# The reciprocal roots of the residual's norms: from ScalarE and VectorE to GpSimd

## The chip, the cores and the metric

The kernel runs on one core of one Trainium2 chip. The metric is the device time of one execution in microseconds (us), lower is better. Times compared are medians of several runs. The profile was taken of one execution, whose own time and span are given below.

## The reference, cut to what matters

Two transformer-like blocks follow one another on a residual of 256 rows and 1024 columns, in float32. Each sub-layer first normalises the residual by its root mean square:

```python
def rmsnorm(x, g):
    xf = x.astype(jnp.float32)
    y = xf * lax.rsqrt(jnp.mean(xf * xf, axis=-1, keepdims=True) + EPS)
    return (y * g.astype(jnp.float32)).astype(x.dtype)
```

```python
h = h + 0.5 * swiglu(rmsnorm(h, g1), w_gate_up1, w_down1)            # ffn0
h = h + mixers(rmsnorm(h, g2)) @ w_mix_out                           # mix: short convolution and Mamba-2
h = h + memory_cross_attention(rmsnorm(h, g3), rmsnorm(mem, gm), ..) # xattn
h = h + 0.5 * swiglu(rmsnorm(h, g4), w_gate_up2, w_down2)            # ffn1
x = rmsnorm(h, final_norm)                                           # final
x = x + [delta_net(rms_norm(x)), memory_attention] @ w_out           # mix_a
x = x + swiglu_2(rms_norm(x))                                        # ffn2
kv = rms_norm(x, ln_kv) @ w_kv                                       # kv (and mix_b, the same norm)
x = x + [window_attention(rms_norm(x)), memory_attention] @ w_out
x = x + swiglu_2(rms_norm(x))                                        # ffn3
return rms_norm(x, ln_final)                                         # out
```

The comments give the names under which the kernel keeps these ten norms. Other norms (of the memory, inside the Mamba-2 and delta-net parts) exist and are not touched here.

## The kernel before, in words

Every weight streams through in 474 pieces of 128 x 1024 (512 KB). A piece lands in one of 10 slots `raw` by a DMA from SP's queue (L401). ScalarE casts it to the high part `w_hi` in one of 6 slots (L1155, `feed`), GpSimd subtracts to get the low part `w_lo`, which overwrites the slot of `raw` (L413, `lows`), and TensorE multiplies three times: high by high, low by high, high by low (L457 to L459, L487 to L489, L516 to L518). A slot of `w_hi` is free again when TensorE is done with the piece six before, a slot of `raw` after ten. In `after(q)` ScalarE feeds all pieces up to q + 6; such calls stand between ScalarE's other work in program order, and that order is written out by hand for every engine. Engines are tied together only by semaphores (`wait_ge`, `then_inc`); each engine executes strictly in its own order.

Stages of kind "pair" compute two weight columns' blocks for the two halves of 128 rows (s = 0 and s = 1) as half pairs of twelve matmuls, "row" stages produce transposed results, "acc" stages accumulate over the hidden dimension. In an FFN's first part, `ffn`, the results rotate over three banks; ScalarE applies Silu with the norm's scale (`gate`, L1220) and VectorE multiplies with the other half, again with the norm's scale (L1725), which frees the bank.

A norm of the residual has three steps. ScalarE squares a half's 1024 columns with an accumulated sum (`square`, L1169, semaphore `n_sq`). ScalarE takes the root of sum / 1024 + eps (`root`, L1174, semaphore `n_sd`). VectorE takes the reciprocal (`rstd`, L1683, semaphore `n_rs`). The sums, roots and reciprocals of all norms lie in the 12 columns of `stats`. For mix, xattn, mix_a, kv and out ScalarE then scales the half in two parts of 512 columns (`normalised`, L1180, into `xn`), TensorE transposes them (`turn`, L593), ScalarE applies the gain and makes the high part (`hi_part`, L1188), VectorE the low part (`lo_part`, L1691), and the matmuls of the stage can begin. For ffn1 to ffn3 the unscaled residual is transposed, and the norm's factor enters only at the gate and at the product, so ScalarE waits for `n_rs` at L1228, between the first casts of the stage. For "final" VectorE itself scales the residual (L2083), after which mix_a's two norms are taken from the result.

ScalarE's functions live in tables; where a function is not in the table that is loaded, an instruction ACT_TABLE_LOAD stands ahead of it. Exp, Silu and the root each need a load when another of them was in use before.

GpSimd does nothing but `lows`, in the order of the pieces, and, in the delta-net part, twelve multiplications with masks (L423, `level`).

Lines that the steps speak of: `root` L1171 to L1174 and its calls (L1283, L1287, L1291, L1463, L1466, L1485, L1498, L1501, L1505, L1594, L1609, L1613, L1661, L1665), `rstd` L1680 to L1683 and its calls in VectorE's order, `lows` L409 to L414.

Of the kernel before, what the change touches and what calls it, by code (L numbers as in the profile page):

```python
# [20 lines left out]
EPS = 1e-6  # L21
# [37 lines left out]
PIECES, P0, G0, A0 = [], {}, {}, {}  # L59
# [42 lines left out]
LEVELS = [2, 4, 8, 16, 32, 64]  # L102
# [6 lines left out]
U0 = {}  # L109
# [26 lines left out]
STAT = {"ffn0": 0}  # L136
# [14 lines left out]
def build(nc, x_in, mem_in, mem2_in, pos_in, w_in, par_in, ident_in, ones_in, tri_in, lvl_in, rope_in,  # L151
          band_in, out):
    ctx = ExitStack()
    with ctx:
# [84 lines left out]
        pick = place("pick", [P, 6, P], F32, HB + 18)  # L239
        ones_at = place("ones_at", [P, 76], F32, CB + 7.3125)  # L240
        ostat = place("ostat", [P, 3, 12], F32, CB + 7.625)
        iX = place("iX", [P, GS, P], F32, HB)
        iY = place("iY", [P, GS, P], F32, HB + 6)
        iQ = place("iQ", [P, GS, P], F32, HB + 12)
# [43 lines left out]
        m_sq, m_sum, m_sd, m_rs, m_t, mem_hi, mem_lo = [sem(f"mem_{s}") for s in ("sq", "sum", "sd", "rs", "t", "hi", "lo")]  # L288
        for s in ("loaded_x0", "loaded_x1", "loaded_par", "loaded_const", "loaded_mem", "loaded_mem2", "loaded_lvl", "loaded_pos", "loaded_band",
                  "ffn_act", "ffn_t", "ffn_hi", "ffn_lo", "short_act", "short_cv", "conv_tap", "conv_first", "conv_act", "short_hi",  # L290
                  "short_lo", "row_step", "scratch", "bc_landed0", "bc_landed1", "seg", "seg_exp", "decay", "x_d", "y_mm", "y_gated",
                  "g_sq", "g_sd", "g_rs", "g_n", "y_t", "y_hi", "y_lo", "mg_part", "merged", "mg_t", "m_hi", "m_lo", "at_score",
                  "at_max", "at_row", "at_exp", "at_den", "at_p", "at_hi", "sink_up", "band_up", "at_rec", "rope_cs", "zeroed", "mem_heads", "s_step", "gl_sq", "gl_sum",
                  "gl_root", "gl_rs", "picks", "g_step", "gseg", "gexp", "gdecay", "lev_e", "lev_p", "lev_q", "lev_x", "go_sq",
                  "go_sum", "go_root", "go_rs", "go_hi", "rope_tab", "rope_sin", "rope_t", "gain_diag", "out_made",
                  "out_done"):
            sem(s)
# [108 lines left out]

        @block.gpsimd
        def _(pool):
            def lows(a, n):  # L409

                for q in range(a, n):
                    pool.wait_ge(hi_made, q + 1)
                    nc.gpsimd.tensor_tensor(w_lo[:, q % RAW, :], raw[:, q % RAW, :],  # L413
                                            w_hi[:, q % HI, :].bitcast(F32), ALU.subtract).then_inc(split_done, 1)  # L414

            lows(0, P0["wo0"])
            pool.wait_ge(W["loaded_lvl"], 16)
            pool.wait_ge(unit_free, U0["x0"])

            def level(i):  # L420

                for c in range(2):
                    nc.gpsimd.tensor_tensor(iE[i % 2][:, 6 * c:6 * c + 6, :], lt[:, :, 256 * c:256 * c + P],  # L423
                                            lvl[:, i:i + 1, :].to_broadcast([P, 6, P]), ALU.mult).then_inc(W["lev_p"], 1)

            level(1)
            for li, lev in enumerate(LEVELS[:-1]):
                if li < 4:
                    lows(P0["wo0"] + li, P0["wo0"] + li + 1)
                pool.wait_ge(unit_done, U0[f"inv{lev}"] + 3)  # L430
                level(li + 2)
            lows(P0["wo0"] + 4, NPIECE)

        @block.tensor
        def _(pe):
# [691 lines left out]
            turn("out", 0, xn)  # L1127
            turn("out", 1, xn)

        @block.scalar  # L1130
        def _(act):
            fn = nc.scalar.activation

            def col(name, i=0, p0=0, p1=P):
                return par[p0:p1, PC[name] + i:PC[name] + i + 1]
# [33 lines left out]
                fn(junk[name][:], x[:, s, :], ACT.Square, accum_out=stat_of(name, "sum")[:, s:s + 1]).then_inc(n_sq, 1)  # L1169

            def root(name, s=None):  # L1171
                a = slice(0, 2) if s is None else slice(s, s + 1)
                act.wait_ge(n_sq, 2 * STAT[name] + (2 if s is None else s + 1))
                fn(stat_of(name, "root")[:, a], stat_of(name, "sum")[:, a], ACT.Sqrt, bias=col("eps"), scale=1.0 / D).then_inc(n_sd, 2 if s is None else 1)  # L1174

            def normalised(name, s):
                act.wait_ge(n_rs, 2 * STAT[name] + s + 1)
# [489 lines left out]
            for s in range(2):  # L1667
                for kt in range(KT):
                    if kt % 4 == 0:
                        act.wait_ge(n_t, 4 * TURN["out"] + 2 * s + kt // 4 + 1)  # L1670
                    fn(out_t[:, kt, s * P:s * P + P], turned("out", s, kt), ACT.Identity, scale=col("ln_final_2", kt)).then_inc(W["out_made"], 1)

        @block.vector
        def _(dve):
            v = nc.vector

            def col(name, i=0, p0=0, p1=P):
                return par[p0:p1, PC[name] + i:PC[name] + i + 1]

            def rstd(name, s=None):  # L1680
                a = slice(0, 2) if s is None else slice(s, s + 1)
                dve.wait_ge(n_sd, 2 * STAT[name] + (2 if s is None else s + 1))
                v.reciprocal(stat_of(name, "rstd")[:, a], stat_of(name, "root")[:, a]).then_inc(n_rs, 2 if s is None else 1)  # L1683

            def lo_part(name, s, gain, hi=u_hi, lo=u_lo, turn=None):
                turn = turn or name
# [29 lines left out]
            def ffn(f, before_down=None):  # L1716
                name, norm = f"ffn{f}_up", f"ffn{f}"
                if G0[name]:
                    dve.wait_ge(row_free, G0[name])
                for j in range(11):  # L1720
                    if j:
                        hid_lo(f, j - 1)
                    for s in range(2):
                        dve.wait_ge(W["ffn_act"], 22 * f + 2 * j + s + 1)
                        v.scalar_tensor_tensor(out=hid[j % 2][:, s, :], in0=bank[FB[(2 * j + s) % 3]][:, 1, :],  # L1725
                                               scalar=stat_of(norm, "rstd")[:, s:s + 1], in1=act_g[j % 2][:, s, :],
                                               op0=ALU.mult, op1=ALU.mult).then_inc(row_free, 1)
# [86 lines left out]
            def attention(stage, scale, probs, pt):  # L1814
# [53 lines left out]
                for n in range(n, len(seq)):  # L1868
                    evacuate(n)
                    yield  # L1870

            dve.wait_ge(W["loaded_par"], 16)

            v.tensor_scalar(small[:, 48:60], par[:, PC["sinks"]:PC["sinks"] + 12], 8.0, None, ALU.mult).then_inc(W["sink_up"], 1)
# [5 lines left out]
            for s in range(2):  # L1880
                for d in range(2):
                    dve.wait_ge(x_turned, 2 * s + d + 1)
                    v.tensor_copy(x[:, s, 512 * d:512 * d + 512], flat(bank[4 + 2 * s + d])).then_inc(x_in_done, 1)
            rstd("ffn0")
            ffn(0)

            add("ffn0_down", 0, 0, 0.5)
            add("ffn0_down", 0, 1, 0.5)
            add("ffn0_down", 1, 0, 0.5)
            rstd("mix", 0)  # L1890
            add("ffn0_down", 1, 1, 0.5)
            lo_part("mix", 0, "mix_norm")
            rstd("mix", 1)
            lo_part("mix", 1, "mix_norm")

            dve.wait_ge(row_free, G0["short_cv"])
# [143 lines left out]
            add("mix", 0, 0)  # L2040
            add("mix", 1, 0)
            add("mix", 0, 1)
            rstd("xattn", 0)
            add("mix", 1, 1)
            rstd("xattn", 1)

            def values(p):
                for s in range(2):
# [14 lines left out]
            lo_part("ffn1", 0, "ffn2_norm")  # L2063
            add("xo", 1, 1)
            lo_part("ffn1", 1, "ffn2_norm")
            rstd("ffn1")
            for kt in range(KT):
                m = v.tensor_scalar(gdiag[:, kt, :], ident[:], col("final_norm", kt), None, ALU.mult)
            m.then_inc(W["gain_diag"], 1)
# [4 lines left out]

            for i in range(4):
                add("ffn1_down", i // 2, i % 2, 0.5)
            rstd("final")
            dve.wait_ge(n_rs, 2 * STAT["final"] + 2)
            dve.wait_ge(unit_free, U0["bacols"])
            dve.wait_ge(x_up, 4 * UPDATES.index("final"))  # L2080
            for i in range(4):
                s, a = i // 2, slice(512 * (i % 2), 512 * (i % 2) + 512)
                v.scalar_tensor_tensor(out=x[:, s, a], in0=x[:, s, a], scalar=stat_of("final", "rstd")[:, s:s + 1], in1=gfin[:, a],  # L2083
                                       op0=ALU.mult, op1=ALU.mult).then_inc(x_up, 1)
            rstd("mix_a", 0)
            rstd("mix_a", 1)
            copy_rows("mem2k", lambda j: mk[j][:])
            lo_part("mix_a", 0, "ln_mix_a")
            for s in range(2):
# [172 lines left out]
            lo_part("ffn2", 0, "ln_ffn_a")  # L2262
            add("wo0", 1, 1)
            lo_part("ffn2", 1, "ln_ffn_a")
            rstd("ffn2")

            def angles():

# [26 lines left out]
            add("ffn2_down", 0, 0)  # L2295
            add("ffn2_down", 0, 1)
            add("ffn2_down", 1, 0)
            rstd("kv", 0)
            add("ffn2_down", 1, 1)
            lo_part("kv", 0, "ln_kv_2", h_hi, h_lo)  # L2300
            rstd("kv", 1)
            lo_part("kv", 1, "ln_kv_2", h_hi, h_lo)
            lo_part("mix_b", 0, "ln_mix_b", turn="kv")
            lo_part("mix_b", 1, "ln_mix_b", turn="kv")
# [98 lines left out]
            lo_part("ffn3", 0, "ln_ffn_b")  # L2403
            add("wo1", 1, 1)
            lo_part("ffn3", 1, "ln_ffn_b")
            rstd("ffn3")
# [4 lines left out]
            rstd("out", 0)  # L2411
            add("ffn3_down", 1, 1)
            rstd("out", 1)
    return nc


# [124 lines left out]
```

## Time and profile before

| | us |
|---|---|
| median of 3 runs | 1682.99 (1682.12 to 1684.34) |
| profiled execution, its own time | 1677.7 |
| its span, first to last instruction | 1675.9 |
| TensorE busy | 1570.6 (94%) |
| ScalarE busy | 837.2 (50%) |
| GpSimd busy | 1160.9 (69%) |
| VectorE busy | 560.6 (33%) |
| GpSimd, low parts, 474 | 1137.9 |
| ScalarE, casts, 474 | 487.6 |

The mean granted clock of TensorE is 0.975 of full speed. In the profile PE is TensorE, PEld its weight loads, DVE VectorE, ACT ScalarE, POOL GpSimd, SP SyncE. Times in a timeline are microseconds from the start of the span. In a row of a timeline the first number is the start, the second the time to the end of the last of the instructions merged in the row (x2 for two), and what stands in brackets is how long the engine was idle before, and what it had waited for.

### The profile page before, as it was taken

The numbers are of one execution on the slowest core, as the hardware profiler recorded it, in microseconds if no ns is written. First come the engines' busy times: TensorE is split into PE (matmuls) and PEld (weight loads), VectorE is DVE, ScalarE is ACT, GpSimd is POOL, SyncE is SP. The second block draws the span as 40 slices with busy tenths as digits, with TensorE's granted clock in tenths as the row PEclk, the third lists the DMA queues.
The fourth block names the chain that finished last, engine by engine and source line by source line (L and its number), as shares of the span: only waits on it lengthen the run. The fifth ranks groups of instructions, "written<-read, shape, count | busy, mean of one in ns | idle before, by whom it ended". The sixth has DMA issues, their size and how long they took to land.

```text
span 1675.9 us, 21716 instructions
## 1 busy us (share of the span) xinstructions
PE 1570.6 (94%) x8686; PEld 1361.1 (81%) x8686; DVE 560.6 (33%) x1042; ACT 837.2 (50%) x1262; POOL 1160.9 (69%) x490
## 2 busy tenths in 40 slices
PE   5999999999868999999999999898999989899997
PEld 4888789999757798878878989886888878778886
DVE  3110018275753232341120686553112045521100
ACT  5444464474555545354453684134544465464443
POOL 5889878887623788478878872615888864278893
PEclk9999999999879999999999999998999989999998
DMA  6555545555522555355545643003555532155561
GB/s 226 187 179 199 186 166 181 200 180 171 173 78 101 178 172 190 100 197 193 178 164 188 200 160 105 1 26 112 179 195 191 190 127 90 49 171 191 178 200 51
DMA packets 71861, 259.79 MB, mean 155 GB/s; under 512 B 7984, under 2 KB 8784, under 8 KB 71504
## 3 DMA queue, kind: packets, MB, share of 16 engines
q1 hardware_dynamic: 68832, 249.59, 45.0%
q10 hardware_dynamic: 2928, 8.81, 1.5%
q8 instruction: 69, 1.13, 0.3%
q14 instruction: 32, 0.26, 0.1%
HBM read 257.29 MB, written 1.08 MB: 154 GB/s over the span
## 4 chain that ended last, share of the span: by engine, by line
PE 85%; ACT 6%; DVE 5%; issue 1%; DMA 1%; POOL 1%; ACTq 0%; DVEq 0%
PE bank L487 13%; PE bank L489 13%; PE bank L488 13%; PE bank L516 5%; PE bank L518 5%; PE bank L517 5%; PE bank L457 5%; PE bank L459 5%; PE bank L458 5%; ACT w_hi L1155 1%; PE bank L624 1%; PE bank L939 1%; PE bank L951 1%; DVE dec L1965 1%; PE bank L950 1%
## 5 line engine op out<-in xcount | busy, mean ns | idle before, releaser
L413 POOL TENSOR_TENSOR w_lo<-raw,w_hi 128x1024 fp32r<-128x1024 f32 x474 | 1137.9, 2423 | 445.7 <-ACT w_hi L1155 445.3
L1155 ACT ACTIVATE w_hi<-raw 128x1024 fp32r<-128x1024 f32 x474 | 487.6, 1055 | 455.2 <-PE bank L489 235.0
L487 PE MATMUL bank<-w_hi,u_hi 128*128 128x512 f32 x880 | 351.9, 400 | 27.5 <-POOL w_lo L413 19.2
L489 PE MATMUL bank<-w_hi,u_lo 128*128 128x512 f32 x880 | 345.6, 393 | 0.0
L488 PE MATMUL bank<-w_lo,u_hi 128*128 128x512 f32 x880 | 345.6, 393 | 0.0
L487 PEld LDWEIGHTS bank<-w_hi,u_hi 128*128 128x128 f32 x880 | 167.4, 190 | 62.5 <-POOL w_lo L413 19.6
L457 PE MATMUL bank<-u_hi,w_hi 128*128 128x256 f32 x688 | 196.9, 286 | 1.7 <-DVE ones_at L2109 1.7
L489 PEld LDWEIGHTS bank<-w_hi,u_lo 128*128 128x128 f32 x880 | 166.9, 190 | 36.0
L458 PE MATMUL bank<-u_lo,w_hi 128*128 128x256 f32 x688 | 194.6, 283 | 0.0
L459 PE MATMUL bank<-u_hi,w_lo 128*128 128x256 f32 x688 | 194.6, 283 | 0.0
L488 PEld LDWEIGHTS bank<-w_lo,u_hi 128*128 128x128 f32 x880 | 167.4, 190 | 33.3
L516 PE MATMUL bank<-w_hi,h_hi 128*128 128x512 f32 x416 | 162.8, 391 | 2.0 <-DVE h_lo L1987 1.4
L518 PE MATMUL bank<-w_hi,h_lo 128*128 128x512 f32 x416 | 162.0, 389 | 0.0
L517 PE MATMUL bank<-w_lo,h_hi 128*128 128x512 f32 x416 | 161.9, 389 | 0.0
L457 PEld LDWEIGHTS bank<-u_hi,w_hi 128*128 128x128 f32 x688 | 131.9, 192 | 5.4 <-issue 3.1
L458 PEld LDWEIGHTS bank<-u_lo,w_hi 128*128 128x128 f32 x688 | 131.9, 192 | 0.3
L459 PEld LDWEIGHTS bank<-u_hi,w_lo 128*128 128x128 f32 x688 | 131.9, 192 | 0.0
L1714 DVE TENSOR_TENSOR h_lo<-bank,h_hi 128x512 fp32r<-128x512 f32 x44 | 30.4, 692 | 247.2 <-ACT h_hi L1206 247.2
L1708 DVE SCALAR_TENSOR_TENSOR x<-bank,x 128x512 f32<-128x512 f32 x32 | 22.0, 688 | 249.5 <-PE bank L518 203.0
L1220 ACT ACTIVATE act_g<-bank,stats 128x256 f32<-128x256 f32 x88 | 41.7, 475 | 120.5 <-PE bank L489 120.4
L1725 DVE SCALAR_TENSOR_TENSOR hid<-bank,stats,act_g 128x256 f32<-128x256 f32 x88 | 42.4, 483 | 161.2 <-ACT act_g L1220 161.2
L516 PEld LDWEIGHTS bank<-w_hi,h_hi 128*128 128x128 f32 x416 | 78.1, 188 | 18.8 <-DVE h_lo L1987 1.9
(396 smaller groups left out, 2130.2 us busy)
## 6 DMA issues: line engine op xcount, KB each, us to landing
raw<-in_w SPq DMA_DIRECT2D x474, 512.0 KB, 4.3
bc<-acs_scratch ACTq DMA_DIRECT2D x8, 512.0 KB, 5.3
mem_t<-in_mem ACTq DMA_DIRECT2D x2, 1024.0 KB, 7.0
xf<-in_x ACTq DMA_DIRECT2D x2, 512.0 KB, 8.4
out<-out_t SPq DMA_DIRECT2D x4, 256.0 KB, 2.8
lvl<-in_lvl ACTq DMA_DIRECT2D x1, 448.0 KB, 5.4
band<-in_band ACTq DMA_DIRECT2D x1, 256.0 KB, 5.4
tri<-in_tri ACTq DMA_DIRECT2D x1, 192.0 KB, 7.7
```

The lines of the kernel that those rows point to most:

```text
L413: nc.gpsimd.tensor_tensor(w_lo[:, q % RAW, :], raw[:, q % RAW, :], w_hi[:, q % HI, :].bitcast(F32), ALU.subtract).then_inc(split_done, 1)
L457: mm(b[:, t, :], w1, hi[:, kt, :], start=first, stop=False, skip_group_check=True)
L458: mm(b[:, t, :], w1, lo[:, kt, :], start=False, stop=False, skip_group_check=True)
L459: m = mm(b[:, t, :], w0, hi[:, kt, :], start=False, stop=last, skip_group_check=True)
L487: mm(b[:], hi[:, kt, a], w_hi[:, q % HI:q % HI + 2, c], start=kt == 0, stop=False)
L488: mm(b[:], hi[:, kt, a], w_lo[:, q % RAW:q % RAW + 2, c], start=False, stop=False)
L489: m = mm(b[:], lo[:, kt, a], w_hi[:, q % HI:q % HI + 2, c], start=False, stop=kt == KT - 1)
L516: mm(b, h_hi[:, q, a], w_hi[:, hsl, c], start=q == 0, stop=False)
L517: mm(b, h_hi[:, q, a], w_lo[:, rsl, c], start=False, stop=False)
L518: return mm(b, h_lo[:, q, a], w_hi[:, hsl, c], start=False, stop=q == n - 1)
L1155: fn(w_hi[:, q % HI, :], raw[:, q % RAW, :], ACT.Copy).then_inc(hi_made, 1)
L1725: v.scalar_tensor_tensor(out=hid[j % 2][:, s, :], in0=bank[FB[(2 * j + s) % 3]][:, 1, :], scalar=stat_of(norm, "rstd")[:, s:s + 1], in1=ac ...
```

## The change

`root` on ScalarE only notes how many pieces have been fed at that place (`norm_at`), and issues nothing. VectorE's `rstd` is gone. GpSimd gets a new `rstd`, which first makes all low parts up to the noted number, then waits for the square's sum, computes sum / 1024 + eps with a tensor_scalar, waits for that, and raises it to the power -0.5 with a tensor_tensor against a constant tile. The constant is written once by VectorE at the start. `lows` now remembers how far it is, and GpSimd's program is written after ScalarE's, because it needs the noted numbers. In each FFN VectorE gets a wait for `n_rs`, which its own program order gave before. The core of the diff:

```diff
+        minus_half = place("minus_half", [P, 2], F32, CB + 7.78125)
...
             def root(name, s=None):
-                a = slice(0, 2) if s is None else slice(s, s + 1)
-                act.wait_ge(n_sq, 2 * STAT[name] + (2 if s is None else s + 1))
-                fn(stat_of(name, "root")[:, a], stat_of(name, "sum")[:, a], ACT.Sqrt, bias=col("eps"), scale=1.0 / D).then_inc(n_sd, 2 if s is None else 1)
+
+                norm_at[name, s] = fed[0]
...
+        @block.gpsimd
+        def _(pool):
+            made = [0]
+
+            def lows(n):
+
+                for q in range(made[0], n):
+                    pool.wait_ge(hi_made, q + 1)
+                    nc.gpsimd.tensor_tensor(w_lo[:, q % RAW, :], raw[:, q % RAW, :],
+                                            w_hi[:, q % HI, :].bitcast(F32), ALU.subtract).then_inc(split_done, 1)
+                made[0] = max(made[0], n)
+
+            def rstd(name, s=None):
+
+                a = slice(0, 2) if s is None else slice(s, s + 1)
+                lows(norm_at[name, s])
+                pool.wait_ge(n_sq, 2 * STAT[name] + (2 if s is None else s + 1))
+                nc.gpsimd.tensor_scalar(stat_of(name, "root")[:, a], stat_of(name, "sum")[:, a], 1.0 / D, EPS, ALU.mult, ALU.add).then_inc(n_sd, 2 if s is None else 1)
+                pool.wait_ge(n_sd, 2 * STAT[name] + (2 if s is None else s + 1))
+                nc.gpsimd.tensor_tensor(stat_of(name, "rstd")[:, a], stat_of(name, "root")[:, a], minus_half[:, a], ALU.pow).then_inc(n_rs, 2 if s is None else 1)
+
+            pool.wait_ge(W["half_set"], 1)
+            rstd("ffn0")
+            rstd("mix", 0)
+            rstd("mix", 1)
+
+            rstd("xattn", 0)
+            rstd("xattn", 1)
+            rstd("ffn1")
+            rstd("final")
+            rstd("mix_a", 0)
+            rstd("mix_a", 1)
+            lows(P0["wo0"])
...
+            rstd("ffn2")
+            rstd("kv", 0)
+            rstd("kv", 1)
+            rstd("ffn3")
+            lows(NPIECE)
+            rstd("out", 0)
+            rstd("out", 1)
...
-            def rstd(name, s=None):
-                a = slice(0, 2) if s is None else slice(s, s + 1)
-                dve.wait_ge(n_sd, 2 * STAT[name] + (2 if s is None else s + 1))
-                v.reciprocal(stat_of(name, "rstd")[:, a], stat_of(name, "root")[:, a]).then_inc(n_rs, 2 if s is None else 1)
...
+                dve.wait_ge(n_rs, 2 * STAT[norm] + 2)
...
+            v.memset(minus_half[:], -0.5).then_inc(W["half_set"], 1)
```

The fifteen calls of VectorE's `rstd` are taken out of its program; the masks between the low parts of the delta-net part stay where they were.

## Rows read from the trace of the kernel before

**Rows 1.** The page: busy time of the engines, and the chain's shares by engine.

```profile
PE 1570.6 (94%) x8686; PEld 1361.1 (81%) x8686; DVE 560.6 (33%) x1042; ACT 837.2 (50%) x1262; POOL 1160.9 (69%) x490
...
PE 85%; ACT 6%; DVE 5%; issue 1%; DMA 1%; POOL 1%; ACTq 0%; DVEq 0%
```

**Rows 2.** One line's instructions, L1174 (root): durations in ns min/median/max, first and last start.

```profile
L1174 ACT ACTIVATE stats<-stats,par x15: 294/295/397, 30.8 to 1666.4; 128x1 f32<-128x1 f32 x10, 128x2 f32<-128x2 f32 x5
L1174 ACT ACT_TABLE_LOAD  x6: 1283/1283/1283, 29.5 to 1662.1; - x6
```

**Rows 3.** The same for L1683 (reciprocal).

```profile
L1683 DVE RECIPROCAL stats<-stats x15: 150/164/166, 31.2 to 1666.7; 128x1 f32<-128x1 f32 x10, 128x2 f32<-128x2 f32 x5
```

**Rows 4.** Timeline of ScalarE at mix: start us, us, engine, line, operation.

```profile
205.32 1.06 ACT L1169 ACTIVATE junk<-x 128x1024 f32<-128x1024 f32 x1 [2.33 <-DVE x L1708]
206.29 0.18 ACT L1169 ACTIVATION_READ_ACCUMULATOR junk<-x 128x1 f32 x1
...
208.31 1.33 ACT L1180 ACTIVATE xn<-x,stats 128x512 f32<-128x512 f32 x2 [0.23 <-DVE stats L1683]
...
212.74 0.25 ACT L1169 ACTIVATION_READ_ACCUMULATOR junk<-x 128x1 f32 x1
...
213.55 1.34 ACT L1180 ACTIVATE xn<-x,stats 128x512 f32<-128x512 f32 x2 [0.23 <-DVE stats L1683]
```

**Rows 5.** The chain that ended last, in order of time: start us, us, what.

```profile
12.37 0.95 ACT w_hi L1155
13.39 4.86 POOL w_lo L413 x2
...
657.54 0.87 PE bank L593 x8
...
939.98 0.87 PE bank L593 x8
```

**Rows 6.** Groups of GpSimd's instructions by line: busy us, mean ns, idle before.

```profile
L2534 POOL MEMSET const-float32-1.0<- 128x1 f32 x1 | 0.1, 99 | 0.0
```

**Rows 7.** Timeline of GpSimd in the delta-net part.

```profile
1080.52 3.59 POOL L423 TENSOR_TENSOR iE<-lt,lvl 128x768 f32<-128x768 f32 x2 [2.12 <-PE bank L939]
```

**Rows 8.** Timeline of ScalarE at kv, second half.

```profile
1359.47 1.33 ACT L1180 ACTIVATE xn<-x,stats 128x512 f32<-128x512 f32 x2 [0.23 <-DVE stats L1683]
1360.71 1.99 ACT L1155 ACTIVATE w_hi<-raw 128x1024 fp32r<-128x1024 f32 x2
1362.98 2.18 ACT L1188 ACTIVATE h_hi<-bank,par 128x128 fp32r<-128x128 f32 x8 [0.28 <-PE bank L593]
```

**Rows 9.** Timeline at ffn0.

```profile
29.23 0.18 ACT L1169 ACTIVATION_READ_ACCUMULATOR junk<-x 128x1 f32 x1
...
31.38 2.01 ACT L1155 ACTIVATE w_hi<-raw 128x1024 fp32r<-128x1024 f32 x2 [0.30 <-DVE stats L1683]
...
35.74 0.50 PE L487 MATMUL bank<-w_hi,u_hi 128*128 128x512 f32 x1 [0.23 <-DVE hid L1725]
```

**Rows 10.** Timeline of GpSimd at xattn.

```profile
638.83 9.50 POOL L413 TENSOR_TENSOR w_lo<-raw,w_hi 128x1024 fp32r<-128x1024 f32 x4 [3.40 <-ACT w_hi L1155]
```

**Rows 11.** Timeline at final and mix_a.

```profile
923.83 0.19 ACT L1169 ACTIVATION_READ_ACCUMULATOR junk<-x 128x1 f32 x1
...
925.43 5.77 POOL L413 TENSOR_TENSOR w_lo<-raw,w_hi 128x1024 fp32r<-128x1024 f32 x2 [5.14 <-ACT w_hi L1155]
...
934.22 2.40 POOL L413 TENSOR_TENSOR w_lo<-raw,w_hi 128x1024 fp32r<-128x1024 f32 x1 [3.02 <-ACT w_hi L1155]
```

**Rows 12.** One line's instructions, L2083 (scaling by the final norm), as in rows 2.

```profile
L2083 DVE SCALAR_TENSOR_TENSOR x<-x,stats,gfin x4: 747/1821/2907, 924.7 to 928.9; 128x512 f32<-128x512 f32 x4
```

**Rows 13.** Timeline at ffn3.

```profile
1475.23 14.28 POOL L413 TENSOR_TENSOR w_lo<-raw,w_hi 128x1024 fp32r<-128x1024 f32 x6 [5.84 <-ACT w_hi L1155]
...
1480.50 0.50 PE L487 MATMUL bank<-w_hi,u_hi 128*128 128x512 f32 x1 [1.73 <-DVE u_lo L1691]
...
1494.49 1.06 ACT L1155 ACTIVATE w_hi<-raw 128x1024 fp32r<-128x1024 f32 x1 [3.13 <-PE bank L489]
```

More of the change, by code:

```diff
@@ L290, in build @@
                   "ffn_act", "ffn_t", "ffn_hi", "ffn_lo", "short_act", "short_cv", "conv_tap", "conv_first", "conv_act", "short_hi",
-                  "short_lo", "row_step", "scratch", "bc_landed0", "bc_landed1", "seg", "seg_exp", "decay", "x_d", "y_mm", "y_gated",
+                  "short_lo", "row_step", "scratch", "bc_landed0", "bc_landed1", "seg", "half_set", "seg_exp", "decay", "x_d", "y_mm", "y_gated",
                   "g_sq", "g_sd", "g_rs", "g_n", "y_t", "y_hi", "y_lo", "mg_part", "merged", "mg_t", "m_hi", "m_lo", "at_score",
@@ L405, in _ @@
             sp.wait_ge(W["out_done"], 64)
[L407 to L432, printed above, removed]
         @block.tensor
@@ L1128, in _ @@
             turn("out", 1, xn)
+        norm_at = {}
         @block.scalar
@@ L1671, in _, with level @@
                     fn(out_t[:, kt, s * P:s * P + P], turned("out", s, kt), ACT.Identity, scale=col("ln_final_2", kt)).then_inc(W["out_made"], 1)
+        @block.gpsimd
[25 more added lines that the diff above has]
+            lows(P0["wo0"])
+            pool.wait_ge(W["loaded_lvl"], 16)
+            pool.wait_ge(unit_free, U0["x0"])
+            def level(i):
+                for c in range(2):
+                    nc.gpsimd.tensor_tensor(iE[i % 2][:, 6 * c:6 * c + 6, :], lt[:, :, 256 * c:256 * c + P],
+                                            lvl[:, i:i + 1, :].to_broadcast([P, 6, P]), ALU.mult).then_inc(W["lev_p"], 1)
+            level(1)
+            for li, lev in enumerate(LEVELS[:-1]):
+                if li < 4:
+                    lows(P0["wo0"] + li + 1)
+                pool.wait_ge(unit_done, U0[f"inv{lev}"] + 3)
+                level(li + 2)
+            rstd("ffn2")
[5 more added lines that the diff above has]
+            rstd("out", 1)
         @block.vector
@@ L1883, in _ @@
                     v.tensor_copy(x[:, s, 512 * d:512 * d + 512], flat(bank[4 + 2 * s + d])).then_inc(x_in_done, 1)
-            rstd("ffn0")
             ffn(0)
@@ L1889, in _ @@
             add("ffn0_down", 1, 0, 0.5)
-            rstd("mix", 0)
             add("ffn0_down", 1, 1, 0.5)
             lo_part("mix", 0, "mix_norm")
-            rstd("mix", 1)
             lo_part("mix", 1, "mix_norm")
@@ L2042, in _ @@
             add("mix", 0, 1)
-            rstd("xattn", 0)
             add("mix", 1, 1)
-            rstd("xattn", 1)
             def values(p):
@@ L2065, in _ @@
             lo_part("ffn1", 1, "ffn2_norm")
-            rstd("ffn1")
             for kt in range(KT):
@@ L2076, in _ @@
                 add("ffn1_down", i // 2, i % 2, 0.5)
-            rstd("final")
             dve.wait_ge(n_rs, 2 * STAT["final"] + 2)
@@ L2084, in _ @@
                                        op0=ALU.mult, op1=ALU.mult).then_inc(x_up, 1)
-            rstd("mix_a", 0)
-            rstd("mix_a", 1)
             copy_rows("mem2k", lambda j: mk[j][:])
@@ L2264, in _ @@
             lo_part("ffn2", 1, "ln_ffn_a")
-            rstd("ffn2")
             def angles():
@@ L2297, in _ @@
             add("ffn2_down", 1, 0)
-            rstd("kv", 0)
             add("ffn2_down", 1, 1)
             lo_part("kv", 0, "ln_kv_2", h_hi, h_lo)
-            rstd("kv", 1)
             lo_part("kv", 1, "ln_kv_2", h_hi, h_lo)
@@ L2405, in _ @@
             lo_part("ffn3", 1, "ln_ffn_b")
-            rstd("ffn3")
             ffn(3)
@@ L2410, in _ @@
             add("ffn3_down", 1, 0)
-            rstd("out", 0)
             add("ffn3_down", 1, 1)
-            rstd("out", 1)
     return nc
```

## The prediction

> **What bounds the kernel now.** I read the totals first, then the chain of work that ended last, then the timelines at the nine places where a norm of the residual is taken. TensorE is busy for 94% of the span and the chain is 85% TensorE [rows 1], so only work that TensorE waits for moves the time. ScalarE and GpSimd are busy for 50% and 69%; what they save or spend beside matmuls is worth nothing. The reader is to see that a norm costs in two ways. At the first norm of the mixer ("mix"), at "kv" and at "out" TensorE has nothing else, and ScalarE's chain from the square to the scaled rows (xn) lies bare. At "xattn", at "mix_a" and at the four FFNs weights are multiplied meanwhile, and the norm is hidden as long as the next weight pieces are split in time.
>
> **What goes.** Fifteen roots of 0.3 us on ScalarE, six of them behind a table load of 1.28 us [rows 2], and fifteen reciprocals on VectorE. For ScalarE that is 7.7 + 4.5 us, nearly all beside matmuls. On the path I count, for each norm, from the end of the square's accumulator to the start of xn. In mix that is 206.47 to 208.31, 1.84 us, for the first half of the rows, with the load in it, and 212.99 to 213.55, 0.56 us, for the second, where the table is already in [rows 4]. "out" and "kv" repeat both within 0.01 us (three places in all).
>
> **What comes.** In their place stand two GpSimd instructions with a wait between them. Call R the time from the accumulator's end to xn in the new kernel: three handovers, a multiply-add and a power, on one or two columns. A handover from ScalarE to GpSimd takes 0.07 (13.32 to 13.39) [rows 5]. The trace holds neither instruction. From below the nearest row is GpSimd's one-column memset, 0.10 [rows 6]: R = 3 x 0.07 + 2 x 0.10 = 0.41, and even that is a gain on 0.56. From above the nearest is its 768-column multiply, 3.59 for two, 1.80 each [rows 7]: R = 0.21 + 3.60 = 3.8. I take 0.20 for the multiply-add (between the memset and ScalarE's root of 0.30) and 0.42 for the power, which is software (an estimate, a bit over that root), so R = 0.83. It lies near the low end because the data is one column, as in the memset. The range keeps both ends in view.
>
> The Trainium skill (GPSIMD Engine Reference, section 4.1, engine selection) advises against elementwise work on GpSimd, since it is about twice as slow there as on VectorE. By that rule two instructions at twice VectorE's reciprocal of 0.16 [rows 3] would give R = 0.85 and a gain of 0.3 us in the sum below; no run here shows whether a power obeys it.
>
> **The places, one by one** (plus is gain).
> mix: both halves are in series on ScalarE: 1.84 + 0.56 - 2R = 2.40 - 2R = +0.74. What is late next is still this chain.
> out: the same, +0.74.
> kv: the first half gains 1.85 - R = 1.02. In the second xn starts R - 0.55 = 0.28 later; behind it in ScalarE's queue stand two weight casts (1360.71 to 1362.70) and then the gain multiply, which has 0.28 to spare [rows 8]. So +1.02, and above R = 0.83 a further R - 0.83 goes.
> ffn0: the multiply that frees the third bank holds TensorE for 0.23. The chain that feeds it gets 1.97 - R shorter (29.41 to 31.38 now) [rows 9], so +0.23 and no more; then TensorE is bound by its own matmuls.
>
> xattn: here the new order costs. GpSimd must first make every low part whose cast ScalarE issued before the norm, and it works on these until 648.33 [rows 10]. ScalarE waits in front of xn, and behind that wait stand the casts of the next pieces, for which GpSimd and then TensorE wait. So xn starts at 648.33 + R - 0.07; a step from xn to ScalarE's next work is 1.24 (1359.47 to 1360.71) [rows 8], a square with its accumulator 1.15 [rows 4], then R, 1.24 again, a cast of 1.06 [rows 13], 0.07, and two low parts of 2.37 [rows 10]: 657.76 + 2R. TensorE wants these two when its turn of the second half ends, 657.54 + 0.87 = 658.41 [rows 5]. Stall 2R - 0.65 = 1.01.
>
> mix_a: the "final" norm's accumulator ends at 924.02 and VectorE's scaling by it begins at 924.7; now at 924.02 + R = 924.85. Scaling and low parts take turns: of four scalings the shortest takes 0.75, the longest 2.9, as long as each of GpSimd's two pieces beside them (5.77) [rows 11, 12]. With a scaling of 0.7 before each piece of 2.37, GpSimd is free at 930.99. Then come xn of mix_a's first half, R - 0.07 later, 1.24, a cast of 1.06, 0.07, the low part of one more piece, 2.40 [rows 11], which stands before the second norm in GpSimd's new order, R - 0.07, 1.24, 1.06, 0.07 and 2.40: 940.39 + 2R. TensorE wants it at 939.98 + 0.87 = 940.85 [rows 5]. Stall 2R - 0.46 = 1.20. Beyond R of 1.1 the first scaling falls behind GpSimd's first piece and the square a piece later: some 1.5 more.
>
> ffn1 to ffn3 (one pattern, three times): the low parts that go ahead end at 1475.23 + 4 x 2.38 = 1484.75. Behind ScalarE's wait stand two casts (2.01), a Silu table load (1.28) and the gate (0.47), then VectorE's multiply (0.48), whose own new wait for the norm is over by then: 1489.0 + R. TensorE ends the half pair that needs the freed bank just before 1494.42; from 1480.50 to there it does five, 2.8 each, so it wants the bank at 1491.6 [rows 13]. So nothing, up to R = 2.6; beyond that, R - 2.6 each.
>
> Sum at R = 0.83: 0.23 + 0.74 + 0.74 + 1.02 - 1.01 - 1.20 = +0.52 us. In general it is 0.23 + 2(2.40 - 2R) + (1.85 - R) - (2R - 0.65) - (2R - 0.46), less the late terms: 9 us for each us of R, 10 above 0.83, and zero at 0.88. The profiled execution took 1677.7 us with a span of 1675.9; the median of the runs shown is 1682.99, 5.3 higher. I carry the difference over to the median: 1682.4.
>
> **Rivals.** What the measurement can tell from no change is 0.2%, 3.4 us.
> A cheap power: R = 0.45. For it speaks the memset of 0.10 [rows 6], against it that a power is no memset. Gain 0.23 + 3.00 + 1.40 - 0.25 - 0.44 = 3.9: 1679.1. Chance 0.18.
> A dear power, on the other side: the power runs lane by lane in software, R = 1.7, both instructions together a little under one 768-column multiply. Then nearly all places pay: 0.23 - 2.00 + 0.15 - 0.87 - 2.75 - 2.94 - 1.5 = -9.7: 1692.7. It decides from R = 1.1, where the late piece at mix_a takes the sum to -3.6. For it: GpSimd needs 2.4 us where ScalarE's cast of the same columns needs 1.06 [rows 10, 13]. Against: with one column there is little to do. Chance 0.30.
> A queue that costs nothing: if casts and low parts at xattn and mix_a catch up in a way that I don't see, only the gains stay, 2.7: 1680.3, within 0.2%. Against it stand the two wanted times above [rows 5]; for it, that TensorE waits for no low part there now, and my model of turns at mix_a rests on four scalings. Chance 0.10.
> A slow first power: its first use, at ffn0, pays once for its code. TensorE's wait there has no slack left [rows 9], so what goes beyond 1.97 - R = 1.14 us is lost. From below the first low parts speak: two in 4.86 us, as later ones [rows 5], so nothing. From above I take two 768-column multiplies, 3.6 [rows 7]: 2.5 lost and the 0.23 with it, 1685.2, within 0.2%. Chance 0.05.
> The Trainium skill (GPSIMD Engine Reference, section 2.1, instruction dispatch) states such a price: the first call of a freshly loaded kernel waits about 6 us for its code. By it the loss would be 4.8 and the time 1687.5; the first low part here shows none of it.
> That the loads merely move is possible at ffn0, ffn1 and ffn3, where Silu loads its own table anyway; it changes no term, since the load ahead of the root itself goes.
>
> **How the numbers follow.** The forecast, R from 0.5 to 1.1, has 0.37; its own range is 1679.5 to 1685.2. Faster by over 0.2%: 0.18 (the cheap power). Within: 0.37 + 0.10 + 0.05 = 0.52. Slower: 0.30. The range reaches over most of the cheap case and over the dear one up to R = 1.75: 1678.4 to 1693.4. Beyond it, up to R = 3.8 and some 36 us, I leave 0.15; below it little, since R = 0.41 gains 4.3.
>
> **What would show it.** In the changed profile: six table loads fewer on ScalarE at the roots' line; the two GpSimd instructions with their durations, which give R directly; xn at mix, kv and out R after the accumulator; xn at xattn only after GpSimd's run of low parts, about 649, and TensorE waiting for a low part around 658 and 941. The prediction is wrong if TensorE waits there for nothing, if an FFN starts to wait for its gate, or if R lies outside 0.5 to 1.1.

## The result and the profile after

The changed kernel is slower: 1684.45 us median of 12 runs (1682.31 to 1687.72) beside 1682.28 for the kernel before (12 runs, 1679.66 to 1684.34), a ratio of 1.0018 with a 95% interval of 1.0010 to 1.0026, so 3.0 us lost (1.7 to 4.4). Run once more beside other kernels it gave 1.0022 (1.0013 to 1.0030). The forecast was a gain of 0.5 us.

First the page of the changed kernel: busy time of the engines, and the chain's shares by engine. Line numbers (L1667) are those of each run's own kernel.

```profile
PE 1573.3 (93%) x8686; PEld 1363.5 (81%) x8686; DVE 554.4 (33%) x1028; ACT 824.5 (49%) x1241; POOL 1168.1 (69%) x520
...
PE 83%; ACT 6%; DVE 6%; POOL 2%; issue 2%; DMA 1%; ACTq 0%; POOLq 0%; DVEq 0%
```

ScalarE lost 12.7 us of work, VectorE 6.2, and GpSimd's busy time grew by 7.2 [rows 1]; none of that is the result. The line that matters is the chain: GpSimd's share went from 1% to 2%, TensorE's from 85% to 83%.

The new instructions, from the groups of GpSimd's instructions by line and shape (busy us, mean ns of one, idle before):

```profile
L1667 POOL TENSOR_TENSOR stats<-stats,minus_half 128x1 f32<-128x1 f32 x10 | 5.4, 543 | 0.8
L1667 POOL TENSOR_TENSOR stats<-stats,minus_half 128x2 f32<-128x2 f32 x5 | 3.6, 722 | 0.7
L1665 POOL TENSOR_SCALAR stats<-stats 128x1 f32<-128x1 f32 x10 | 1.9, 190 | 30.5 <-ACT junk L1145 30.3
L1665 POOL TENSOR_SCALAR stats<-stats 128x2 f32<-128x2 f32 x5 | 1.0, 203 | 5.9 <-ACT junk L1145 5.7
```

A power takes 0.54 us on one column and 0.72 on two, the multiply-add 0.19. Timeline of the changed kernel at mix, beside [rows 4]:

```profile
206.00 0.18 ACT L1145 ACTIVATION_READ_ACCUMULATOR junk<-x 128x1 f32 x1
206.27 0.19 POOL L1665 TENSOR_SCALAR stats<-stats 128x1 f32<-128x1 f32 x1 [1.08 <-ACT junk L1145]
206.55 0.55 POOL L1667 TENSOR_TENSOR stats<-stats,minus_half 128x1 f32<-128x1 f32 x1
207.13 1.33 ACT L1155 ACTIVATE xn<-x,stats 128x512 f32<-128x512 f32 x2 [0.94 <-POOL stats L1667]
...
211.56 0.25 ACT L1145 ACTIVATION_READ_ACCUMULATOR junk<-x 128x1 f32 x1
...
212.75 1.33 ACT L1155 ACTIVATE xn<-x,stats 128x512 f32<-128x512 f32 x2 [0.94 <-POOL stats L1667]
```

From the accumulator's end (206.18) to xn is 0.95 us: that is R on one column. For the first half it replaces 1.84, for the second 0.56. Timeline of the changed kernel at xattn:

```profile
642.88 9.48 POOL L1656 TENSOR_TENSOR w_lo<-raw,w_hi 128x1024 fp32r<-128x1024 f32 x4 [3.40 <-ACT w_hi L1131]
...
647.32 0.19 ACT L1145 ACTIVATION_READ_ACCUMULATOR junk<-x 128x1 f32 x1
...
652.45 0.19 POOL L1665 TENSOR_SCALAR stats<-stats 128x1 f32<-128x1 f32 x1
652.72 0.54 POOL L1667 TENSOR_TENSOR stats<-stats,minus_half 128x1 f32<-128x1 f32 x1
653.29 1.34 ACT L1155 ACTIVATE xn<-x,stats 128x512 f32<-128x512 f32 x2 [5.78 <-POOL stats L1667]
...
663.75 0.50 PE L461 MATMUL bank<-w_hi,mm_hi 128*128 128x512 f32 x1 [1.29 <-POOL w_lo L1656]
```

The sum of squares is ready at 647.51, but GpSimd first ends its four low parts, at 652.36. ScalarE stands for 5.78 us in front of xn, the casts behind it come late, and TensorE waits 1.29 us for a low part. Timeline of the changed kernel at final and mix_a, and below it ScalarE's square in the kernel before:

```profile
929.42 0.19 ACT L1145 ACTIVATION_READ_ACCUMULATOR junk<-x 128x1 f32 x1
...
930.11 0.69 POOL L1667 TENSOR_TENSOR stats<-stats,minus_half 128x2 f32<-128x2 f32 x1
930.76 5.21 POOL L1656 TENSOR_TENSOR w_lo<-raw,w_hi 128x1024 fp32r<-128x1024 f32 x2
930.83 7.02 DVE L2104 SCALAR_TENSOR_TENSOR x<-x,stats,gfin 128x512 f32<-128x512 f32 x4 [2.41 <-POOL stats L1667]
936.56 1.06 ACT L1145 ACTIVATE junk<-x 128x1024 f32<-128x1024 f32 x1 [5.06 <-DVE x L2104]
...
939.43 1.27 PE L567 MATMUL bank<-ident,xn 128*128 128x128 f32 x8 [0.23 <-ACT xn L1155]
...
949.13 0.50 PE L461 MATMUL bank<-w_hi,um_hi 128*128 128x512 f32 x1 [2.09 <-POOL w_lo L1656]
...
951.42 0.63 PE L463 MATMUL bank<-w_hi,um_lo 128*128 128x512 f32 x1
```

```profile
926.20 1.04 ACT L1169 ACTIVATE junk<-x 128x1024 f32<-128x1024 f32 x1
```

GpSimd's first low part now starts 0.07 us ahead of VectorE's scaling, and the next square starts at 936.56, 5.7 after the scaling's start; it was 1.5 before. TensorE waits 0.23 us for xn and 2.09 us for a low part. What follows the second wait was in no term of the prediction. Two stretches of the changed kernel; in each row the stretch, its length, the busy time of TensorE, its weight loads, VectorE, ScalarE and GpSimd with their numbers of instructions, the granted clock as a share of full speed, the DMA share and GB/s:

```profile
950.80:954.00 3.20, 3.20 (x9) 2.43 (x9) 1.59 (x6) 3.20 (x9) 3.20 (x3) 0.50 0.00 0
954.20:956.00 1.80, 1.80 (x9) 1.47 (x9) 1.80 (x8) 0.35 (x2) 1.80 (x1) 1.00 0.01 5
```

For 3.4 us (950.7 to 954.1) the granted clock is 0.50, 1.2 instead of 2.4 GHz; a matmul starts every 0.43 us instead of 0.23, which costs 1.7.

To price the places I took the start of each instruction of TensorE, ScalarE and VectorE in the changed kernel less its start before, and read by how much that shift steps at a place:

| place | forecast (R = 0.83) | its formula at R = 0.95 | step in the profile (plus is gain) |
| --- | --- | --- | --- |
| ffn0 | +0.23 | +0.23 | +0.52 |
| mix | +0.74 | +0.50 | +0.27 |
| kv | +1.02 | +0.78 | +0.91 |
| out | +0.74 | +0.50 | +0.54 |
| xattn | -1.01 | -1.25 | -1.58 |
| mix_a | -1.20 | -1.44 | -4.57 |
| ffn1 to ffn3 | 0 | 0 | within 0.04 each |
| sum | +0.52 | -0.68 | -3.91 |

At ffn0 the text expected of bare_gpsimd below still has 0.28; the shift goes there from +0.21 to -0.31. The steps' sum lies within the measured interval. The spans of the two profiled executions differ by more, 7.3 us, and two larger steps stand at none of the nine places.

The first is the state-space stretch, 417 to 446 us, where the changed kernel's profile loses 4.5. That is no effect of the change, as one kernel of the experiments shows. TensorE's longest wait there, in the kernel before, the changed one, and covered_gpsimd below, which takes its norms as the kernel before does up to 640 us (us in total, times, longest):

```profile
PE bank L752 <- DVE dec L2000: 3.8, 1, 3.8
```

```profile
PE bank L726 <- DVE dec L2025: 8.1, 1, 8.1
```

```profile
PE bank L726 <- DVE dec L2043: 8.1, 1, 8.1
```

So the long wait stands where nothing ahead of it was changed, and all nine profiles taken after the first have 7.7 to 8.3 there. The one profile of the kernel before had a short stretch, and its own 1677.7 us lies 4.6 below the median.

The second is a gain. The kernel before has a stretch at the lower clock from 1427.9 to 1431.3, in the second block's window attention. Both profiles of the changed kernel are at full clock in the same work, and their shift steps by 1.7 there. The same work in the kernel before and in the changed kernel, in rows as above:

```profile
1428.00:1431.20 3.20, 3.20 (x9) 2.49 (x9) 0.54 (x2) 0.00 (x0) 0.00 (x0) 0.50 0.00 0
```

```profile
1437.60:1440.80 3.20, 2.92 (x16) 2.45 (x14) 1.98 (x7) 0.24 (x1) 0.00 (x0) 1.00 0.00 0
```

With it the steps sum to -2.2, which lies within the interval too. Whether the change moves this stretch is not shown: final_old and early_table lack it as well, the other five kernels below have it.

### The profile page after: what moved, and what is told of

The parts are those of the page before. It is cut to its first block, busy times and chain, and to the rows that moved or that the text cites. A ratio compares the mean times of both kernels' runs of the same rounds, so it can differ in the third digit from the quotient of the medians.

```text
span 1683.2 us, 21713 instructions
## 1 busy us (share of the span) xinstructions
PE 1573.3 (93%) x8686; PEld 1363.5 (81%) x8686; DVE 554.4 (33%) x1028; ACT 824.5 (49%) x1241; POOL 1168.1 (69%) x520
## 3 DMA queue, kind: packets, MB, share of 16 engines
HBM read 257.29 MB, written 1.08 MB: 154 GB/s over the span
## 4 chain that ended last, share of the span: by engine, by line
PE 83%; ACT 6%; DVE 6%; POOL 2%; issue 2%; DMA 1%; ACTq 0%; POOLq 0%; DVEq 0%
PE bank L461 13%; PE bank L462 13%; PE bank L463 13%; PE bank L490 5%; PE bank L491 5%; PE bank L492 5%; PE bank L431 5%; PE bank L433 5%; PE bank L432 5%; POOL w_lo L1656 2%; ACT w_hi L1131 2%; PE bank L598 1%; PE bank L913 1%; PE bank L925 1%; PE bank L924 1%
```

## The experiments

Each was timed in five rounds beside the kernel before. The medians of the latter are 1682.61 us for the first four and 1681.71 for the other four.

**Which places gain.** bare_gpsimd and covered_gpsimd split the change in two. A set GP names the norms that take GpSimd's path; the others keep root and reciprocal. The set shown is that of bare_gpsimd; covered_gpsimd has the other three, final, mix_a and xattn.

```diff
+        GP = ['ffn0', 'ffn1', 'ffn2', 'ffn3', 'kv', 'mix', 'out']
...
-                norm_at[name, s] = fed[0]
+                if name in GP:
+                    norm_at[name, s] = fed[0]
+                    return
+                a = slice(0, 2) if s is None else slice(s, s + 1)
+                act.wait_ge(n_sq, 2 * STAT[name] + (2 if s is None else s + 1))
+                fn(stat_of(name, "root")[:, a], stat_of(name, "sum")[:, a], ACT.Sqrt, bias=col("eps"), scale=1.0 / D).then_inc(n_sd, 2 if s is None else 1)
```

> The root and reciprocal of before at xattn, final and mix_a; the two GpSimd instructions everywhere else. Theory (the loss lies at two places, where the norm stands in GpSimd's queue beside the low parts): by the trace of the changed kernel the other places gain 0.28 (ffn0) + 0.27 (mix) + 0.91 (kv) + 0.54 (out) = 2.0 us, so 1680.3 beside 1682.3, and TensorE waits for no low part at xattn and mix_a. Rival (phase): what the changed kernel lost lies in the state-space stretch, where its profile shows 4.4 us more between 417 and 446 us because all work arrives 0.5 us earlier and VectorE's decay instructions meet GpSimd's low parts; that stretch is as in the changed kernel here, so +4.4 - 2.0 = +2.4 us, 1684.7, and the 4.4 us stand there again.

Measured: 1678.98, ratio 0.9980 (0.9971 to 0.9989): 3.4 us faster (1.9 to 4.9). The theory's 2.0 is at the near end of that; the rival's 1684.7 is out. The long wait of 8.1 us in the state-space stretch is there, and the kernel is faster all the same. TensorE's waits for low parts in the whole span, in the kernel before, in bare_gpsimd and in the changed kernel (us in total, times, longest): the two that the first has, the second has too, and the third has four.

```profile
PE bank L487 <- POOL w_lo L413: 19.2, 2, 18.3
```

```profile
PE bank L461 <- POOL w_lo L1662: 18.7, 2, 18.1
```

```profile
PE bank L461 <- POOL w_lo L1656: 22.1, 4, 18.1
```

The steps are 0.53 at ffn0, 0.53 at mix, 0.92 at kv and 0.53 at out. This profile also has a stretch at the lower clock that the kernel before lacks, from 216.5 to 219.9, just behind the step at mix, which costs 1.6.

> The reverse: GpSimd's two instructions at xattn, final and mix_a only, root and reciprocal of before elsewhere. Theory: the losses alone, 1.7 (xattn) + 4.6 (mix_a, 1.7 of it in a stretch at the lower clock) = +6.3 us, 1688.6. Rival (phase): up to 417 us the kernel is that of before, so the state-space stretch costs nothing more; with both terms the changed kernel would have been 8.7 slower and it was 2 to 3, so the two places cost at most about 2: 1684.3.

Measured: 1688.10, ratio 1.0034 (1.0021 to 1.0047): 5.7 us slower (3.5 to 7.9). The theory's 6.3 is inside. The rival's 1684.3, 1.7 us slower, is below the interval. The steps are 1.60 at xattn and 4.59 at mix_a, as in the changed kernel. The gain and the loss are thus two separate things, which add up to the small difference measured.

**What costs at mix_a.** final_old takes the name "final" out of GP alone.

> The changed kernel with the root and reciprocal of before at the norm named final alone, so that VectorE's four scalings start about 0.5 us earlier, before GpSimd's first low part. Theory (collision): mix_a's loss falls from 4.6 us to what R alone gives, 2 x 0.95 - 0.46 = 1.4, and the lower clock after TensorE's wait goes: 1684.45 - 3.2 = 1681.3, about 0.06% under the kernel before. Rival (queue): it is GpSimd's run of low parts ahead of mix_a's own two norms that costs, whatever the scalings do: 1684.4 as the changed kernel.

Measured: 1680.93, ratio 0.9993 (0.9983 to 1.0003). The time is the theory's (1681.3), its mechanism only in part. Timeline of final_old, and then the stretch that answers to the one at the lower clock above, in the same columns:

```profile
931.77 5.77 POOL L1662 TENSOR_TENSOR w_lo<-raw,w_hi 128x1024 fp32r<-128x1024 f32 x2 [5.13 <-ACT w_hi L1132]
937.63 0.52 POOL L1673 TENSOR_SCALAR stats<-stats 128x1 f32<-128x1 f32 x1
...
938.80 1.34 ACT L1161 ACTIVATE xn<-x,stats 128x512 f32<-128x512 f32 x2 [5.12 <-POOL stats L1675]
...
949.27 0.50 PE L461 MATMUL bank<-w_hi,um_hi 128*128 128x512 f32 x1 [2.06 <-POOL w_lo L1662]
```

```profile
950.80:954.00 3.20, 3.20 (x16) 2.66 (x15) 2.16 (x9) 3.20 (x9) 3.20 (x3) 1.00 0.01 4
```

The scaling leads again, and still TensorE waits 2.06 us for the low part, since xn now stands behind GpSimd's two low parts, which end at 937.54. TensorE wants the low part at 940.85 in the kernel before; moved by the shift ahead of this place (5.59 and 6.35 us) that is 946.44 in the changed kernel and 947.20 here, so the low part is 2.69 late there and 2.07 here. So the queue makes most of the wait, as the rival said, and the collision 0.6. The stretch at the lower clock is gone too, as the last row shows. The step at mix_a is 2.35 instead of 4.57.

**Does each place pay by R?** two_powers makes the power twice in series, no_epsilon leaves out the multiply-add (and with it the small constant under the root).

two_powers:

```diff
+                half[0] += 1
+                nc.gpsimd.tensor_tensor(stat_of(name, "rstd")[:, a], stat_of(name, "root")[:, a], minus_half[:, a], ALU.pow).then_inc(W["pow_half"], 1)
+                pool.wait_ge(W["pow_half"], half[0])
                 nc.gpsimd.tensor_tensor(stat_of(name, "rstd")[:, a], stat_of(name, "root")[:, a], minus_half[:, a], ALU.pow).then_inc(n_rs, 2 if s is None else 1)
```

no_epsilon, beside the factor D ** -0.5 that the square's activation gets as its scale:

```diff
-                nc.gpsimd.tensor_scalar(stat_of(name, "root")[:, a], stat_of(name, "sum")[:, a], 1.0 / D, EPS, ALU.mult, ALU.add).then_inc(n_sd, 2 if s is None else 1)
-                pool.wait_ge(n_sd, 2 * STAT[name] + (2 if s is None else s + 1))
-                nc.gpsimd.tensor_tensor(stat_of(name, "rstd")[:, a], stat_of(name, "root")[:, a], minus_half[:, a], ALU.pow).then_inc(n_rs, 2 if s is None else 1)
+                nc.gpsimd.tensor_tensor(stat_of(name, "rstd")[:, a], stat_of(name, "sum")[:, a], minus_half[:, a], ALU.pow).then_inc(n_rs, 2 if s is None else 1)
```

> The changed kernel with the power made twice, one after the other, so that R grows by 0.62 us (0.55 and one handover) at one column, 0.78 at two. Theory (every place pays by R, as in the sum of the prediction): mix 1.24, out 1.24, kv 1.24, xattn 1.24, mix_a 1.24 + 0.78 for final, ffn0 0.2, the other FFNs nothing: +7.2 us, 1691.6. Rival (hidden): at xattn and mix_a the casts and low parts go by whole pieces, so that the extra R disappears there, and only mix, kv, out and ffn0 pay: +3.9, 1688.4.

Measured: 1692.26, ratio 1.0059 (1.0046 to 1.0071). The theory's 1691.6 is inside, the rival's 1688.4 below the interval. Timeline of two_powers: xn at mix is 1.57 us after the accumulator's end (206.77), and TensorE's waits grew at both covered places, from 1.29 to 2.50 and from 0.23 and 2.09 to 1.62 and 2.68:

```profile
208.34 1.33 ACT L1155 ACTIVATE xn<-x,stats 128x512 f32<-128x512 f32 x2 [1.58 <-POOL stats L1671]
...
665.05 0.50 PE L461 MATMUL bank<-w_hi,mm_hi 128*128 128x512 f32 x1 [2.50 <-POOL w_lo L1657]
...
942.14 1.27 PE L567 MATMUL bank<-ident,xn 128*128 128x128 f32 x8 [1.62 <-ACT xn L1155]
...
952.44 0.50 PE L461 MATMUL bank<-w_hi,um_hi 128*128 128x512 f32 x1 [2.68 <-POOL w_lo L1657]
```

That is 1.21 and 1.98 more, for 2 x 0.62 = 1.24 and 1.24 + 0.78 = 2.02 worked out. Nothing of the longer R is hidden at these two places.

> The changed kernel without the multiply-add: the square is scaled by one over the root of D, and the power takes its sum; the small constant under the root is left out. R falls from 0.95 to 0.68 at one column. Theory (every place pays by R): 0.27 x 9 = 2.4 us less than the changed kernel, 1682.0. Rival (hidden at xattn and mix_a): 0.27 x 5 = 1.35 less, 1683.1.

Measured: 1681.52, ratio 1.0000 (0.9992 to 1.0009), 2.9 us less than the changed kernel beside it, where the theory had 2.4 and the rival 1.35. Timeline of no_epsilon: xn at mix is 0.66 us after the accumulator's end (206.42), and TensorE's waits are 0.62 and 0.97, less than in the changed kernel at both places.

```profile
207.08 1.33 ACT L1155 ACTIVATE xn<-x,stats 128x512 f32<-128x512 f32 x2 [0.66 <-POOL stats L1665]
...
662.68 0.50 PE L461 MATMUL bank<-w_hi,mm_hi 128*128 128x512 f32 x1 [0.62 <-POOL w_lo L1656]
...
946.35 0.50 PE L461 MATMUL bank<-w_hi,um_hi 128*128 128x512 f32 x1 [0.97 <-POOL w_lo L1656]
```

So R of 0.66, 0.95 and 1.57 gives 0, 3.0 and 9.9 us of loss against the kernel before: 10.3 and 11.1 us for each us of R (with 3.7, the second run of the changed kernel, 12.8 and 10.0). The prediction had 9 to 10. It put the break-even at R = 0.88; measured it is 0.66, give or take the interval's 1.4 us, some 0.14 of R. The slope is rough, since the three kernels' profiles also differ in their stretches at the lower clock, by up to 1.7 us each.

**Order in GpSimd's queue.** norm_first lets fewer low parts stand ahead of the norm.

```diff
+        AHEAD = {("xattn", 0): 2, ("xattn", 1): 1, ("mix_a", 0): 1, ("mix_a", 1): 1}
...
-                lows(norm_at[name, s])
+                lows(norm_at[name, s] - AHEAD.get((name, s), 0))
...
             rstd("final")
+            pool.wait_ge(x_up, x_at("mix_a", 0))
```

> The changed kernel with GpSimd's order turned at the two places: at xattn two low parts fewer stand before the first norm and one fewer before the second, at mix_a one fewer before each, and after final GpSimd waits until VectorE has scaled the first half of the rows. Theory (queue order): xn at xattn and mix_a comes about 4 us earlier, the waits of TensorE for low parts there (1.3 and 2.1 us) go, and the gains of the other places stay: -2.0 against the kernel before, about 1680.4, or 1679 as the kernel with GpSimd at the bare places alone measured. Rival (GpSimd's work is late whatever its order, as the pieces moved behind the norm come late instead): the waits stay, 1684.4.

Measured: 1678.88, ratio 0.9983 (0.9975 to 0.9992): 2.9 us faster than the kernel before (1.3 to 4.2), about as bare_gpsimd; the rival's 1684.4 is out. Timeline of norm_first at xattn, and TensorE's waits for low parts in the whole span:

```profile
641.54 4.78 POOL L1657 TENSOR_TENSOR w_lo<-raw,w_hi 128x1024 fp32r<-128x1024 f32 x2 [3.40 <-ACT w_hi L1132]
...
646.40 0.19 POOL L1666 TENSOR_SCALAR stats<-stats 128x1 f32<-128x1 f32 x1
...
647.25 1.34 ACT L1156 ACTIVATE xn<-x,stats 128x512 f32<-128x512 f32 x2 [1.08 <-POOL stats L1668]
```

```profile
PE bank L461 <- POOL w_lo L1657: 18.7, 2, 18.1
```

ScalarE waits 1.08 us in front of xn instead of 5.78. Of TensorE's four waits for low parts the two at xattn and mix_a are gone, and the steps there are 0.00. The change's arithmetic on GpSimd stays; only its place in the queue moved.

**What lay bare, the root or its table?** early_table is the kernel before with one root of a constant ahead of the first square at ffn0, mix, kv and out. At mix:

```diff
+            def early(i):
+                fn(table[:, i:i + 1], col("eps"), ACT.Sqrt)
...
+            early(1)
             square("mix", 0)
             root("mix", 0)
```

> The kernel before, its roots on ScalarE and its reciprocals on VectorE, with one more root of a constant on ScalarE ahead of the first square at ffn0, mix, kv and out, so that the table is loaded in the 2.3 us in which ScalarE waits there for the rows (a load is 1.28, a root 0.29). Theory (what lies bare is the table load, not the root): 1.28 us less at mix, kv and out, 0.23 at ffn0, nothing in GpSimd's queue: -4.1 us, 1678.3 beside 1682.4; a chain of 0.56 us after the load beats GpSimd's 0.95. Rival (the load is covered, or the extra root makes the square late): within 1 us of the kernel before.

Measured: 1675.93, ratio 0.9965 (0.9951 to 0.9979): 5.9 us faster (3.5 to 8.2), the fastest kernel here. The theory's 4.1 is inside, the rival's 1 us out. Timeline of ScalarE at mix in early_table:

```profile
202.69 1.28 ACT L1173 ACT_TABLE_LOAD   x1
203.98 0.20 ACT L1173 ACTIVATE table<-par 128x1 f32<-128x1 f32 x1
204.99 1.06 ACT L1170 ACTIVATE junk<-x 128x1024 f32<-128x1024 f32 x1 [0.81 <-DVE x L1716]
205.96 0.18 ACT L1170 ACTIVATION_READ_ACCUMULATOR junk<-x 128x1 f32 x1
206.18 0.29 ACT L1178 ACTIVATE stats<-stats,par 128x1 f32<-128x1 f32 x1
206.70 1.33 ACT L1184 ACTIVATE xn<-x,stats 128x512 f32<-128x512 f32 x2 [0.23 <-DVE stats L1691]
```

The load stands in the idle time ahead of the square, of which 0.81 of 2.33 us is left, and from the accumulator's end to xn is 0.56 us for either half. So what lay bare was the load of the table. The steps are 1.28 at mix, 1.27 at kv, 1.29 at out and 0.54 at ffn0, 4.4 in all; these are the effect of the early root. Two stretches at the lower clock differ besides: 216.5 to 219.9 is one here (1.6 lost), and the one of the kernel before at 1428 is missing (1.7 gained).

**The changed kernel once more.**

> The changed kernel unaltered, for its time beside the others of this set and for a second profile. Theory: TensorE waits 1.3 us at xattn and 2.1 at mix_a for low parts again; the stretch at the lower clock behind the wait at mix_a, which cost 1.7 us in the first profile, is there again if the wait brings it, and 1684.5. Rival (chance): no such stretch at mix_a, and the loss there is 2.9 us.

Measured: 1684.46, ratio 1.0022 (1.0013 to 1.0030). The waits are 1.28, 0.23 and 2.09, and the lower clock is there again, from 951.3 on. So the rival, a chance stretch in the first profile, is out as far as two profiles can tell.

## Why the prediction was wrong

It had the main mechanism right and sized it wrongly: the places where the chain lies bare gain, the places where GpSimd's queue of low parts delays xn lose, and the other FFNs do nothing. At mix_a two parts of the loss were in none of its terms. The measured time lies within the stated range only because that was 15 us wide, to take in both prices of a power; this is no merit of the sum.

**R.** "I take 0.20 for the multiply-add ... and 0.42 for the power, which is software (an estimate, a bit over that root), so R = 0.83." The multiply-add was right (0.19), the power is 0.54, and R 0.95. By the prediction's own slope that turns +0.52 into -0.68. On two columns, at final, R is 1.2.

**mix_a.** This is the step that failed most: "Stall 2R - 0.46 = 1.20", against 4.57. At the measured R the formula gives 1.44. The queue alone makes it 2.07, as final_old shows: GpSimd's multiply-add beside VectorE's scaling takes 0.52 instead of 0.19, and its two low parts end 0.2 later than my turns had it. The trace of the kernel before had this already: its two low parts end at 925.43 + 5.77 = 931.20 [rows 11], and my turns had 930.99. The scaling that falls behind GpSimd's first piece adds 0.6; I had named that with 1.5, "beyond R of 1.1", and left it out at 0.83, but on two columns R is 1.2. A restart of TensorE adds 0.3 (below, at xattn), and the lower clock 1.7, for which I had no term. Together 2.07 + 0.6 + 0.3 + 1.7 = 4.7, for a step of 4.57.

**xattn.** "Stall 2R - 0.65" gives 1.25 at the measured R, and the wait is 1.29. The step is 1.58: a wait costs TensorE 0.29 more than it lasts. Matmuls otherwise start every 0.23 us and overlap; the first one after the wait takes 0.50 us, not 0.39, and overlaps with nothing before it, and the next starts 0.34 after it.

**ffn0.** The forecast took away a wait of 0.23 and gained "+0.23 and no more". The step is 0.52, and 0.53 or 0.54 in the six other profiles with a shorter chain at ffn0. That is the wait and the 0.29 of a restart, which the prediction left out at this place too; rows 9 show the first matmul of 0.50 us.

**mix, kv, out.** The formulas at the measured R hold within 0.13 at kv and out. mix gave 0.27 instead of 0.50. In all four profiles with the granted clock at 0.5 for 3.4 us from 210 or 211 us on (the changed kernel twice, final_old, no_epsilon) mix gave less than its formula. bare_gpsimd and norm_first, without it there, gave 0.53 and 0.52, though the former has its stretch from 216.5 on, behind the step. That is a coincidence of place, not a test.

**The rivals.** The dear power did not come, since R stayed within 0.5 to 1.1; but one thing that it brings, the scaling behind GpSimd's first piece, which it put "Beyond R of 1.1", came through final's two columns. The queue that costs nothing is refuted by covered_gpsimd. A slow first power is not in the trace: at ffn0 it took 0.70 us, on the two columns of final 0.69. The Trainium skill (GPSIMD Engine Reference, section 2.1, instruction dispatch) has the first call of a freshly loaded kernel wait about 6 us for its code; no power here shows it. By the Trainium skill (GPSIMD Engine Reference, section 4.1, engine selection) elementwise work takes about twice VectorE's time on GpSimd, and an estimate from that and VectorE's reciprocal of 0.16 [rows 3] is 0.32 for the power. The measured 0.54 is 3.4 times the reciprocal, so the estimate, and R = 0.85 with it, was too low; no run has a power on VectorE to compare with.

**The base.** Carrying the terms from the profiled execution over to the median was harmless here, since the short state-space stretch touches none of the nine places. (1682.99 less 0.52 is 1682.5; the prediction has 1682.4.) Comparing the two spans would have given 7.3 us.

**Open.** What brings the lower clock at mix_a. The three profiles with waits of 0.23 and about 2.08 (the changed kernel twice, covered_gpsimd) have it from 950 or 951 on. final_old with 2.06 alone and no_epsilon with 0.97 don't, but two_powers, with the longest waits, has its stretch only from 964 on. Open as well is why the stretch at 1428 is missing in four profiles and one at 216.5 stands in two. Each is worth 1.6 to 1.7 us, more than half of what was measured, and none was in the prediction.

## What to carry to other kernels

Moving a step to an engine with free time costs what stands ahead of it in that engine's queue, and that can be more than the step: look at what the receiving engine does when the input comes ready, and place the step there. When a root waits behind a table load, move the load, not the root: the activation can be called early on a constant, in idle time that the profile shows; here that gave 4.4 us by the steps. Where gains and losses of one change nearly cancel, split it by place; the halves here were -3.4 and +5.7 us, and the whole +3.0.

## What the runs showed of the hardware

A power on GpSimd takes 0.54 us for one column of 128 rows and 0.72 for two, so the second column adds only 0.18. GpSimd's small multiply-add takes 0.52 us instead of 0.19 beside VectorE's scaling by the final norm (final_old). At xattn TensorE's first matmul after a wait takes 0.50 instead of 0.39 us, and the next starts 0.34 later instead of 0.23, so that a wait of 1.29 costs 1.58. A stretch of 3.4 us at the lower clock (1.2 GHz) costs 1.6 to 1.7 us where matmuls fill it (at 950, 216 and 1428 us), which is more than the wait at xattn.
